# A second block's attention heads, paired on half arrays and woven into its projections

## The diff under test

The projections come in an order of their own (`PROJ`): those of the stick-breaking heads first, then the forgetting, the differential and the sparse ones. The heads are ten units of two heads each, and one list (`SECOND_ORDER`) places their steps among the groups of the projections; the `phi` chunks stand in the seventh unit's values, and three units (the first selected one and the last two) have no groups beside them. In a unit each head uses half of the array: scores contract 64 (or 32) rows of q and k as they lie, values write 64 columns. The staging into `QS` and `VS` falls away. ScalarE alone now copies the turned probabilities out of PSUM (before, VectorE did half). The bias strips are read reversed by the DMA's window and a negative stride, so that the nine `flip` matmuls and their copies fall away, as do the matmuls for the compressed bias, which GpSimd now copies. The forgetting heads' decay is one matmul of 64 rows per head in place of two of 4 rows. The sigmoid of the gates is made of Exp and a reciprocal, without a table change.

```diff
+PROJ = [("z", 8), ("z", 10), ("v2", 4), ("z", 9), ("z", 11), ("fg",), ("z", 4), ("z", 6), ("v2", 5), ("v2", 2), ("z", 5),
+        ("z", 7), ("v2", 3), ("z", 0), ("z", 2), ("v2", 0), ("z", 1), ("z", 3), ("v2", 1), ("kvc",), ("z", 12), ("z", 14),
+        ("v2", 6), ("z", 15), ("z", 13)]
+UNITS = [("stick", 0), ("stick", 1), ("fox", 0), ("fox", 1), ("diff", 0), ("diff", 1),
+         ("slc", 0), ("win", 0), ("slc", 1), ("win", 1)]
...
-MIXER_ORDER = mixer_order()
-PROJ_ORDER = woven([GROUP] * (22 * KT), [("vector", j) for j in range(4)] + [("windows",)] + [("none",)] * 12
-                   + [("flip", h) for h in range(9)])
+def second_order():
...
+    def values(u, gaps, more={}):
+        n, pair = u + 1, [("keep", u)] if UNITS[u][0] in ("stick", "fox", "diff") else []
+        parts = [[("turn", u, 0)], [("turn", u, 1)], [("pv", u, 0)] + scores(n, 0), [("turn", u, 2)],
+                 [("pv", u, 1)] + scores(n, 1) + norm(n, 0), [("turn", u, 3)], [("pv", u, 2)] + scores(n, 2) + norm(n, 1),
+                 [("pv", u, 3)] + pair + scores(n, 3) + norm(n, 2),
+                 ([("onorm", u)] if UNITS[u][0] == "diff" else []) + norm(n, 3)]
+        for i, (part, gap) in enumerate(zip(parts, gaps)):
+            out.extend(part + more.get(i, []))
+            groups(gap)
...
+    groups(3)
+    for q in range(QT):
+        out.extend(scores(0, q) + (norm(0, q - 1) if q else []))
+        groups(3)
+    out.extend(norm(0, 3))
+    groups(4)
+    values(0, [2, 2, 4, 2, 4, 2, 4, 4, 7])
+    values(1, [1, 1, 3, 1, 3, 1, 4, 4, 8])
+    values(2, [1, 1, 3, 1, 3, 1, 3, 4, 7], {0: [("factor", 2)]})
+    values(3, [1, 1, 3, 1, 3, 1, 4, 4, 8])
+    values(4, [1, 1, 3, 1, 3, 1, 4, 4, 8])
+    values(5, [2, 2, 3, 1, 3, 1, 3, 3, len(PROJ) * KT - at[0] - 18])
+    values(6, [0] * 9, {0: [("kp", 0)], 2: [("kp", 1)], 4: [("kp", 2)]})
+    values(7, [2, 2, 4, 2, 4, 2, 4, 4, 8])
+    values(8, [0] * 9, {0: [("kc", 0)], 1: [("kc", 1)], 3: [("kc", 2)], 5: [("cscores", 0)], 7: [("cnorm", 0)],
+                        8: [("cscores", 1), ("cturn", 0), ("cnorm", 1), ("cvalue", 0), ("keep", 8 - 1)]})
+    values(9, [0] * 9, {1: [("cturn", 1)], 4: [("cvalue", 1)], 7: [("keep", 9)]})
...
+    half = [slice(0, 64), slice(64, P)]
+    def scores(u, q):
...
+        for x in range(2 if kind == "diff" else 1):
+            for a in range(2):
+                take_scores(a, u, q, a, x)
+            for a in range(2):
+                part = slice(64 * a + 32 * x, 64 * a + 32 * x + 32) if kind == "diff" else half[a]
+                mm = e.matmul(m.sb[a][:, 0:w], m.z(zq)[part, rows], m.z(zk)[part, 0:w], start=True, stop=kind != "fox")
...
+        if kind == "fox":
+            for a in range(2):
+                e.matmul(m.sb[a][:, 0:w], m.FL2[half[a], rows], m.FR[half[a], 0:w], start=False, stop=True).then_inc(
+                    *c.up("scored", ("scored", u, q, a, 0)))
...
+    def turn(u, k):
+        for a in range(2):
+            e.wait_ge(*c.at("pn", u, QT - 1, a))
...
+            for x in range(k, QT):
+                tr = e.transpose(m.ptb[a][:, P * (x - k):P * (x - k) + P], m.causal[a][x][:, P * k:P * k + P], m.ident)
...
+    def pv(u, k):
...
+        for a in range(2):
+            mm = e.matmul(bank[half[a], P * k:S], m.v2(i)[:, k, half[int(kind == "win") if nsa else a]],
+                          m.turned2[k % 2][a][:, 0:S - P * k], start=first, stop=k == QT - 1 and not nsa,
+                          skip_group_check=True)
...
-        if kind == "diff":
-            for x in range(2):
-                take_scores(x, i, q, x)
-                e.wait_ge(*c.at("qs", "diff", j, a))
-                e.matmul(m.sb[x][:, 0:w], m.QS[:, x, rows], m.Z2[:, j + 2, 0:w], start=True, stop=True).then_inc(
...
-            e.matmul(m.ob[:, P * k:S], m.VS[:, a, k, :], m.PT[:, CAUSAL_POFF[k]:CAUSAL_POFF[k] + w],
-                     start=n == 0 and k == 0 and kind != "nsa", stop=k == QT - 1, skip_group_check=True).then_inc(
...
     gemm = projections()
-    for what, *which in PROJ_ORDER:
+    for what, *which in SECOND_ORDER:
         if what == "group":
             next(gemm)
```

More of the change, by code:

```diff
@@ L63, in load_order @@
 def load_order():
-    out, l = [], 0
+    out = []
     for name in TILES:
-        if name[0] == "ada":
+        if name[0] == "ada" or name in PROJ:
             continue
+        if name == ("phi", 0):
+            out += PROJ
         out.append(name)
@@ L175 @@
 CONV_ORDER = band_order()
[L177 to L202, removed]
-    return out
@@ L614, in projections @@
     def projections():
-        for name in GEMM[N["z", 3]:N["fg",] + 1]:
+        for name in PROJ[3:]:
             yield from chunk(name, m.HH, m.HL)
             after_projection(name)
[L619 to L634, removed]
+        for j in range(N_PHI):
+            if j == 0:
+                e.wait_ge(*c.at("kp", 1))
+            yield from chunk(("phi", j), m.KPH, m.KPL, k0=KT * j, n_cols=64)
@@ new lines, in bias_vector, with turn_gates @@
+    def bias_vector(j):
+        n = BV // 4
+        take_misc("bv", j)
+        e.wait_ge(*c.at("loaded", "buckets"))
+        e.wait_ge(*c.at("loaded", "table"))
+        e.wait_ge(*c.at("table_end"))
+        e.matmul(m.misc[0:9, 0:n], m.ST[0:33, 40:49], m.CV[0:33, n * j:n * j + n], start=True, stop=True).then_inc(
+            *c.up("bias_mm", ("bv_mm", j)))
+    def turn_gates():
+        take_misc("gt")
+        e.wait_ge(*c.at("fg"))
+        for q in range(QT):
+            tr = e.transpose(m.misc[:, P * q:P * q + P], m.FG[:, P * q:P * q + P], m.ident)
+        tr.then_inc(*c.up("v_turned", ("gates_turned",)))
@@ new lines, in compressed @@
+    def compressed(what, j):
+        if what == "cscores":
+            for a in range(2):
+                take_scores(a, "c", j, a)
+            for a in range(2):
+                for q in range(QT):
+                    mm = e.matmul(m.sb[a][:, 32 * q:32 * q + 32], m.z(12 + j)[half[a], P * q:P * q + P], m.KC[half[a], 0:32],
+                                  start=True, stop=True, skip_group_check=True)
+                mm.then_inc(*c.up("scored", ("scored", "c", j, a)))
+        elif what == "cturn":
+            e.wait_ge(*c.at("cnormal", j))
+            for a in range(2):
+                e.wait_ge(*c.at("pt", *state["pt"][a]))
+                state["pt"][a] = "c", j, a
+                for q in range(QT):
+                    at = 2 * P * j + P * a + 32 * q
+                    tr = e.transpose(m.ptb[a][0:32, P * q:P * q + P], m.CV[:, at:at + 32], m.ident)
+                tr.then_inc(*c.up("turned", ("turned", "c", j, a)))
+        elif what == "cvalue":
+            bank = outputs("slc", j)
+            for a in range(2):
+                e.wait_ge(*c.at("pt", "c", j, a))
+            for a in range(2):
+                mm = e.matmul(bank[half[a], :], m.VC[:, :], m.turnedc[a][0:32, :], start=False, stop=True,
+                              skip_group_check=True)
+            mm.then_inc(*c.up("valued", ("pv", "c", j)))
@@ new lines, in compression, with normed_o @@
+    def compression(step):
+        if step == 1:
+            take_misc("kcn")
+            e.wait_ge(*c.at("kc_sq"))
+            e.matmul(m.misc[:, 0:32], m.bo64, m.sq2[0][:, 0:32], start=True, stop=True).then_inc(*c.up("mean_done", ("kcn",)))
+        elif step == 2:
+            take_misc("vc")
+            e.transpose(m.misc[0:32, 0:P], m.KC[:, 32:64], m.ident).then_inc(*c.up("v_turned", ("vc_turned",)))
+    def normed_o(u):
+        take_misc("on", u)
+        e.wait_ge(*c.at("o_sq", u))
+        e.matmul(m.misc[:, :], m.bo64, m.O2HF[:, PAIR["diff"] + UNITS[u][1], :], start=True, stop=True).then_inc(
+            *c.up("mean_done", ("on", u)))
@@ L647, in tensor_program @@
-    whole(gemm)
[L648 to L671, removed]
@@ L755, in tensor_program @@
-    for what, *which in MIXER_ORDER:
-        mixer(what, *which)
+        elif what == "vector":
+            bias_vector(*which)
+        elif what == "gates":
+            turn_gates()
+        elif what == "factor":
+            decay_factor(*which)
+        elif what == "scores":
+            scores(*which)
+        elif what == "turn":
+            turn(*which)
+        elif what == "pv":
+            pv(*which)
+        elif what == "onorm":
+            normed_o(*which)
+        elif what == "kc":
+            compression(*which)
+        elif what in ("cscores", "cturn", "cvalue"):
+            compressed(what, *which)
@@ L1025, in normed, with v2_raw @@
-        rstd(m.tmp[2 + s], ("zn", z)).then_inc(*c.up("norm", ("z_rstd", z)))
+        i = NORMED.index(z)
+        if i >= 2:
+            e.wait_ge(*c.at("z", NORMED[i - 2]))
+        rstd(m.rstd2[i % 2], ("zn", z)).then_inc(*c.up("norm", ("z_rstd", z)))
+    def v2_raw(name):
+        before = [x[1] for x in PROJ if x[0] == "v2"]
+        at = before.index(name[1])
+        if at:
+            e.wait_ge(*c.at("v2_turned", before[at - 1]))
```

(235 more changed lines are left out.)

793 lines of the change are left out of this document (327 added, 466 removed).

## The program it belongs to

```python
def second_block(x, c, rel_bias, ...):
    h = rmsnorm(x, norm_mix_g[l]) * (1.0 + sc_a) + sh_a
    proj = h @ w_in[l]                       # 1024 -> 25 tiles of 128 columns
    (a_q, a_k, a_v, b_q, b_k, b_v, b_f, c_q, c_k, c_v,
     d_q, d_kc, d_vc, d_ks, d_vs, d_kw, d_vw, d_g) = jnp.split(proj, split_pts, axis=-1)
    o_a = diff_attention(...)                # 4 heads: two softmaxes of 32-wide halves, subtracted, then an rmsnorm
    o_b = forgetting_attention(...)          # 4 heads: softmax of scores plus cum[q] - cum[k] of log-sigmoids
    o_c = stick_breaking_attention(...)      # 4 heads: exp(log_beta + reversed running sum of log_keep)
    o_d = native_sparse_attention(...)       # 4 query heads, three branches over compressed, selected and windowed keys
    mixed = jnp.concatenate([o_a, o_b, o_c, o_d], axis=-1) @ w_out[l]
    x = x + gt_a * mixed
    ...                                      # then a gated feed-forward part
```

## Where the time went without the edit

| | |
|---|---|
| time, median of 3 runs | 2777.29 us (2776.44 to 2779.17) |
| profiled execution, its own time | 2778.84 us |
| profiled execution, its span | 2777.0 us |
| TensorE matmul busy | 2621.4 us (94%) |
| VectorE busy | 1434.9 us (52%) |
| ScalarE busy | 932.4 us (34%) |
| GpSimd busy | 160.4 us (6%) |
| mean granted TensorE clock | 0.95 |

### Profiler output for the unedited kernel

One profiled execution on the slowest core, in us unless ns is written; L12 is line 12 of the kernel. 1 busy time (PEld: TensorE's weight loads), 2 busy tenths in 40 slices (PEclk: granted clock), 3 DMA queues, 4 the chain that ended last, 5 costly groups with the idle time before them and its releaser, 6 DMA issues.

```text
span 2777.0 us, 29493 instructions
## 1 busy us (share of the span) xinstructions
PE 2621.4 (94%) x11163; PEld 2003.8 (72%) x11163; DVE 1434.9 (52%) x2654; ACT 932.4 (34%) x1585; POOL 160.4 (6%) x112
## 2 busy tenths in 40 slices
PE   8999999999999999999999999989876777999999
PEld 6666788688888666678878888857653434788887
DVE  4666555555544666655545554453345545455532
ACT  3344322332322334432233222243333333333321
POOL 0000000111110000000011111000000000100000
PEclk9999999999999999999999999999966767999999
DMA  4211333233334221133323333423200000232332
GB/s 137 69 61 61 98 115 114 76 125 118 122 122 137 65 70 58 60 99 114 114 79 126 114 121 122 136 61 130 68 23 0 1 0 1 69 106 94 97 118 88
DMA packets 67211, 242.17 MB, mean 87 GB/s; under 512 B 7510, under 2 KB 7766, under 8 KB 67072
## 3 DMA queue, kind: packets, MB, share of 16 engines
q1 hardware_dynamic: 65088, 234.44, 26.2%
q0 software_dynamic: 832, 3.75, 0.4%
q10 hardware_dynamic: 1152, 2.10, 0.2%
HBM read 238.12 MB, written 2.13 MB: 87 GB/s over the span
## 4 chain that ended last, share of the span: by engine, by line
PE 90%; DVE 6%; ACT 2%; issue 1%; DMA 0%; POOLq 0%; POOL 0%; SPq 0%; DVEq 0%; ACTq 0%
PE bank L398 26%; PE bank L400 25%; PE bank L399 25%; PE bank L497 2%; PE bank L520 2%; PE bank L725 1%; PE bank L509 1%; PE bank L415 1%; PE bank L485 1%; PE bank L682 1%; PE bank L696 1%; PE bank L690 1%; PE bank L438 1%; PE bank L689 1%; PE bank L691 1%
## 5 line engine op out<-in xcount | busy, mean ns | idle before, releaser
L398 PE MATMUL bank<-HH,WH 128*128 128x512 f32 x2088 | 865.9, 415 | 32.3 <-DVE HL L1269 24.3
L400 PE MATMUL bank<-HH,WL 128*128 128x512 f32 x2088 | 819.1, 392 | 0.0
L399 PE MATMUL bank<-HL,WH 128*128 128x512 f32 x2088 | 817.9, 392 | 0.0
L1243 DVE TENSOR_TENSOR WL<-WR,WH 128x1024 fp32r<-128x1024 f32 x393 | 489.0, 1245 | 392.8 <-ACT WH L797 392.6
L797 ACT ACTIVATE WH<-WR 128x1024 fp32r<-128x1024 f32 x393 | 414.4, 1055 | 672.3 <-PE bank L400 585.7
L398 PEld LDWEIGHTS bank<-HH,WH 128*128 128x128 f32 x2088 | 394.6, 189 | 162.5 <-issue 86.1
L399 PEld LDWEIGHTS bank<-HL,WH 128*128 128x128 f32 x2088 | 395.0, 189 | 91.4 <-issue 18.1
L400 PEld LDWEIGHTS bank<-HH,WL 128*128 128x128 f32 x2088 | 394.0, 189 | 84.4
L398 PE MATMUL bank<-FH,WH 128*128 128x512 f32 x528 | 206.6, 391 | 0.0
L400 PE MATMUL bank<-FH,WL 128*128 128x512 f32 x528 | 205.7, 390 | 0.0
L399 PE MATMUL bank<-FL,WH 128*128 128x512 f32 x528 | 205.5, 389 | 0.0
(11 more groups left out here) (295 smaller groups left out, 3005.6 us busy)
## 6 DMA issues: line engine op xcount, KB each, us to landing
WR<-in_weights SPq DMA_DIRECT2D x441, 512.0 KB, 3.6
xT<-in_x SPq DMA_DIRECT2D x8, 256.0 KB, 6.8
out_x<-xT ACTq DMA_DIRECT2D x8, 256.0 KB, 3.8
WINN<-bias_vectors POOLq DMA_DIRECT2D x1, 1824.0 KB, 8.2
WIND<-bias_vectors POOLq DMA_DIRECT2D x1, 1024.0 KB, 11.9
AUX<-in_aux SPq DMA_DIRECT2D x1, 768.0 KB, 9.0
AUX<-in_aux POOLq DMA_DIRECT2D x1, 384.5 KB, 3.7
WIND<-bias_vectors POOLq DMA_DIRECT2D x1, 256.0 KB, 11.8
```

The source lines that it names most:

```text
L398: e.matmul(bank, hi, hi_x[:, k0 + k, :], start=first and k == 0, stop=False)
L399: e.matmul(bank, hi, lo_x[:, k0 + k, :], start=False, stop=False)
L400: mm = e.matmul(bank, lo, hi_x[:, k0 + k, :], start=False, stop=last and k == nk - 1)
L1243: e.tensor_tensor(m.WL[:, r, :, :], m.WR[:, r, :, :], m.WH[:, s, :, :].bitcast(F32), ALU.subtract).then_inc(*c.up("split_lo", ("lo", n)))
```

## On the chip

Change in run time: -5.1%.

The changed kernel takes 2635.8 us (median of 4 runs, 2635.5 to 2636.5) against 2777.0 us before: ratio 0.949, 95% interval 0.9474 to 0.9507, 141 us less. The forecast was 2576 us, 2535 to 2620. It had the direction, and named 201 us where 141 came.

A forecast was written before the change was run, and what follows sets the result against it. No engine was held full where the change acts; TensorE's 240 us at full clock plus 15 and 50 us gave a 305 us stretch, ending 201 us earlier at 2157 us. Forecast 2576 us, range 2535 to 2620.

The forecast's parts named there:

- 201 us: End of the heads: forecast at 2157 us instead of 2358 us, 201 us earlier, all of it gained by the kernel.
- 15 us for waits while projections are laid between the heads: Stick-breaking units: VectorE fits only tightly beside the projections, so TensorE waits there add 15 us.
- TensorE's work at full clock, 240 us: Overlapped stretch: 120 us for 22 projection chunks, 100 for heads, some 20 for norms and turned V, 240 us.
- 50 us for the last units: Last units, no groups beside them: phi chunks, waits between two dependent engines and a falling clock add 50 us.
- together 305 us: Stretch from the fourth projection on, starting at 1852 us: lasts 305 us and ends at 2157 us.
- every later step waits for this end: After the heads: all later work waits for their end, so the whole 201 us is gained.
- The low clock was assumed for the end alone: Last units: the clock falls there again, counted within their 50 us; TensorE's 240 us sum was taken at full clock.
- 100 us for the heads: Ten head units on TensorE: between 72 and 125 us, a unit's scores and values 2.15 us each if halves run together.
- VectorE in the stick-breaking units: VectorE needs about 160 us for heads and 45 for projections; fits, but tightly there, 15 us of TensorE waits.
- Slower was rightly held unlikely: Whole kernel: chance of being slower 0.02, within 0.2% 0.01, faster by over 0.2% 0.97.
- the way to the other side: Overlap: weight splits queue behind head chains, TensorE starves at low clock, overlap returns nothing, halves cost more issues, 2790 us.

## Review

### Why the prediction was right in direction and wrong in size

**The main cause of the 141 us is not the overlap of heads and projections.** A group is three matmuls of a projection, and the change laid the heads' steps between such groups. With the projection groups put back ahead of all heads, the heads still in pairs on half arrays, the kernel took 2669.1 us: 109 us of the gain over 2778.2 us were still there, and laying the heads between the projection groups added only 33 us. With full arrays as well it took 2681.7 us against 2777.8 us in the same session, so 96 us need neither this overlap nor half arrays. They belong to what is left of the change: two heads to a step, no staging, the small stages that fell away, and the phi chunks (narrow matmuls of 64 columns that compress the keys), gates and decays that now stand beside other work. No run parted these.

The traces say in what form the time went. The table takes the stretch from 1845 us to the first `mixed` chunk, in us. "Low clock" is half of TensorE's busy time at the low level, read from the trace's own record of the granted clock. "Work" is the rest of its busy time, as it would be at full clock.

| kernel | stretch | no matmul | low clock | work |
|---|---|---|---|---|
| before | 515 | 103 | 90 | 322 |
| changed | 370 | 56 | 56 | 257 |
| changed, groups ahead | 403 | 99 | 48 | 256 |
| changed, groups ahead, full arrays | 417 | 88 | 34 | 295 |
| changed, full arrays | 363 | 54 | 16 | 293 |
| changed, waits filled | 350 | 42 | 33 | 275 |

So the change took 65 us of work away from TensorE, 47 us of time without a matmul and 34 us of low clock. Between the first row and the one with groups ahead and full arrays, 98 us in this stretch, 56 are low clock, 27 work and 15 time without a matmul. In the kernel before, some 49 us passed between the last projection and the first scores (compression, strips for the compressed keys, gates, two table changes). The clock was 0.57 there (1993 to 2045 us). In this gap and the heads behind it TensorE waited 18.4 + 13.4 + 9.7 = 41.5 us for q and decay operands staged by VectorE, 8.0 of them in the gap; those waits are gone.

**The step that failed: 15 us for waits while projections are laid between the heads.** The forecast took TensorE's work at full clock, 240 us, and added 15 us for waits in the stick-breaking units and 50 us for the last units with their phi chunks, waits and low clock, together 305 us. Measured were 370 us. Up to 2125 us, where the units without projection groups begin, TensorE had 42 us without a matmul and lost another 28 us to the low clock: 70 us in place of 15. That is 55 of the 65 us that are missing. Behind 2125 us it was 14 + 28 us and 11 us of phi matmuls (96 at 0.11 us), 53 us, so the 50 us of the forecast were right. The work without the phi matmuls was 247 us against 240. The stretch began 7 us earlier than the forecast had it, so that its end is 58 us late. That every later step waits for this end, so that what the stretch gains the kernel gains, held: its end came 144 us earlier (2358 to 2214 us), and the kernel took 141 us less.

The mechanism behind it is argued from the waits in the trace: the heads' steps hang on each other across three engines, and each engine goes through its list in order. A group of three projection matmuls fills 0.7 us. Ahead of the first turns of the two stick-breaking units, with several groups laid between, TensorE still waited 10.3 us for ScalarE's last tile, and in the overlapped units as a whole 24.5 us for a score bank that VectorE was still reading. Compared with the run without overlap, the groups hid 43 of 99 us, and some 9 us of that went back to the low clock.

**The low clock was assumed for the end alone; it was in the overlapped part too, and it cost as much as the waits.** With TensorE kept busy by 18 useless matmuls (some 15 us of work), 16 of them in its three longest waits ahead of a turn, the kernel took 2614.6 us, 21 us less, and the mean clock of the stretch went from 0.83 to 0.90. The filled waits were 14 us, as much as the fills themselves took; the gain is the 23 us of low clock that went. With 28 useless wide matmuls among the phi chunks it took 2627.1 us, 9 us less. The phi chunks show it best: in the changed kernel TensorE is busy without a gap from 2143 to 2179 us and yet goes at 0.50 for all of it, a phi matmul every 0.21 us. With the 3.4 us wait ahead of them filled, they began at 0.11 us. The Trainium skill, "TensorE: Matmul & The Clock Gate", section "HAM oscillation — how this bites in real kernels", describes this kind of loss, there for waits on DMA: bursts of matmuls that each start slow because of the wait before them. The traces agree, with the 0.21 and 0.11 us beside them. The wait is not all of it: in the same run the clock fell again at 2157.6 us, in a row of phi matmuls with no wait before them.

**Half arrays: the rate was right, the worth was not.** The forecast took 100 us for the heads, between 72 us if the halves run together and 125 us if not. They do: a 512-column step for both heads took 1.01 us against 1.72 us on full arrays. The Trainium skill, "TensorEngine Tiling (Array Packing)", section "Theoretical Speedup", says up to twice for a dimension of 64 or less; the trace shows 1.7 times. But undoing the half arrays inside the overlap gave 2628.1 us, 8 us faster than the change. TensorE had 36 us more of work (293 us against 257), and lost 40 us less to the low clock (16 us against 56), with a mean clock of 0.95 in place of 0.83. Only without the overlap were half arrays worth something, 12.6 us. That the clock stayed up because the longer matmuls kept TensorE busier is argued from this, not shown by itself.

**VectorE in the stick-breaking units was named rightly, and sized too low.** With its mask, running sum and subtraction cut to two columns the kernel took 2622.5 us, 13 us less. The forecast had set aside 15 us for the waits there, but from 1845 to 1960 us, where these units stand, TensorE had 26 us without a matmul.

**Slower was rightly held unlikely.** TensorE did starve at times at the low clock, as the way to the other side had it, but the overlap still returned 33 us against the run without it.

### What to carry to other kernels

Where short dependent steps go through several in-order engines, first look at the steps themselves (two heads per step, no staging, small stages beside other work): here these together gave 96 us, the overlap with a full stream of matmuls 33 us. When forecasting an overlap, do not add up TensorE's work at full clock: count each wait left, and the work behind it at half clock. And before matmuls are made smaller or packed in a stage that waits anyway, check the granted clock: here matmuls that did more than needed cost nothing.

### What the runs showed of the hardware that was not expected

- 18 float32 matmuls whose results are thrown away, nearly all placed in waits, made the kernel 21 us faster (2635.8 to 2614.6 us); a turn behind a filled wait took 1.04 us in place of 1.97 us.
- A stream of matmuls without a gap, 96 of 64 columns with the steps of one unit between them, stayed at the low clock from 2143 to 2179 us when it began there (0.21 us for each narrow one). Begun at the high clock in another run they went at 0.11 us each, until the clock fell among the last of them with no wait before it.
- Full-array matmuls, 1.7 times as long for a pair of heads, gave a shorter stretch than half-array ones (mean clock 0.95 against 0.83, 2628.1 against 2635.8 us).
